# An eleven-slot ring for the first 88 expert value rows, with their sums and weight turns four steps later

## The diff under test

The first 88 of the `v` rows of tile 0 go round eleven slots; the three new ones lie in buffers that the later tiles use, at that time idle. The sums of these 22 groups, and the three weight turns that belong to them, come four ticks later in TensorE's list, and the row that the sum frees is eleven back in place of eight. From row 88 on, the ring has eight slots and the sums their old ticks, so that groups 21 and 22 are both summed at tick 125. The number of gathers, matmuls and bytes is the same.

```diff
+LONG_RING, LONG, LATER = RING + 3, 88, 4
...
+def slot_of_v(i):
+
+    return i % LONG_RING if i < LONG else i % RING
...
+def former_v(i):
+
+    return next((k for k in range(i - 1, -1, -1) if slot_of_v(k) == slot_of_v(i)), None)
...
 def tick_of_sum(n, i):
 
-    return n * UNIT + 4 * i + 3 + LEAD
+    return n * UNIT + 4 * i + 3 + LEAD + (LATER if 8 * n + i < LONG // 4 else 0)
...
-        at(n * UNIT + LEAD).insert(0, ("spread", n))
+        at(n * UNIT + LEAD + (LATER if UNIT * n < LONG else 0)).insert(0, ("spread", n))
...
+        more_v = [hT_all[:, 2560:3584], hT_all[:, 3584:4608], vb[:, 2:4, :].rearrange("p t d -> p (t d)")]
...
-                if i >= RING:
-                    pool.wait_ge(v_free, (i - RING) // 4 + 1)
+                if former_v(i) is not None:
+                    pool.wait_ge(v_free, former_v(i) // 4 + 1)
                 nc.gpsimd.indirect_dma_start(
-                    v_ring[:, i % RING, :], None, peer_v,
+                    v_rows(i), None, peer_v,
...
+            sums_at = {}
+            for n in range(UNITS):
+                for i in range(8):
+                    sums_at.setdefault(tick_of_sum(n, i), []).append((n, i))
...
-                if tick >= LEAD + 3 and (tick - LEAD) % 4 == 3 and tick < SPLIT + LEAD:
-                    expert_sums(*divmod((tick - LEAD) // 4, 8))
+                for n, i in sums_at.get(tick, ()):
+                    expert_sums(n, i)
```

More of the change, by code:

```diff
@@ L152, with turn_of_v @@
 assert list(COLLECTED) == sorted(range(TILES), key=lambda t: gathers_of_tile(t)[-1])
+def slot_of_v(i):
+    return i % LONG_RING if i < LONG else i % RING
+def former_v(i):
+    return next((k for k in range(i - 1, -1, -1) if slot_of_v(k) == slot_of_v(i)), None)
+def turn_of_v(i):
+    return sum(slot_of_v(k) == slot_of_v(i) for k in range(i + 1))
 def tick_of_sum(n, i):
-    return n * UNIT + 4 * i + 3 + LEAD
+    return n * UNIT + 4 * i + 3 + LEAD + (LATER if 8 * n + i < LONG // 4 else 0)
 def branches(part):
@@ L632, in layer @@
         u_landed = [sem(f"u_landed{i}") for i in range(RING)]
-        v_landed = [sem(f"v_landed{i}") for i in range(RING)]
+        v_landed = [sem(f"v_landed{i}") for i in range(LONG_RING)]
         u_free = sem("u_free")
@@ L666, in piece_ap, with v_rows @@
             return w_ring[:, slot_of[pieces[w]], 0:length]
+        def v_rows(i):
+            slot = slot_of_v(i)
+            return v_ring[:, slot, :] if slot < RING else more_v[slot - RING]
         def x_of(t):
@@ L820, in gather_v @@
                     used(pool, ("places_t", n))
-                if i >= RING:
-                    pool.wait_ge(v_free, (i - RING) // 4 + 1)
+                if former_v(i) is not None:
+                    pool.wait_ge(v_free, former_v(i) // 4 + 1)
                 nc.gpsimd.indirect_dma_start(
-                    v_ring[:, i % RING, :], None, peer_v,
-                    bass.IndirectOffsetOnAxis(idx_v[:, n % 2, j:j + 1], 0)).then_inc(v_landed[i % RING], 16)
+                    v_rows(i), None, peer_v,
+                    bass.IndirectOffsetOnAxis(idx_v[:, n % 2, j:j + 1], 0)).then_inc(v_landed[slot_of_v(i)], 16)
             def gather_row(m):
@@ L1175, in expert_sums @@
                 for c in range(4):
-                    pe.wait_ge(v_landed[(4 * q + c) % RING], 16 * ((4 * q + c) // RING + 1))
+                    pe.wait_ge(v_landed[slot_of_v(4 * q + c)], 16 * turn_of_v(4 * q + c))
                 for half in range(2):
@@ L1181, in expert_sums @@
                                               spread[:, P * i + 32 * c:P * i + 32 * c + 32],
-                                              v_ring[:, (4 * q + c) % RING, 512 * half:512 * half + 512],
+                                              v_rows(4 * q + c)[:, 512 * half:512 * half + 512],
                                               start=(n == mine[0] and i == 0 and c < strips),
```

## The program it belongs to

```python
def peer_ffn(h, w_pq, sub_keys, u, v):
    ...
    s_top, i_top = lax.top_k(s, PEER_TOPK)
    ...
    best, sel = lax.top_k(cand.reshape(n, PEER_HEADS, PEER_TOPK * PEER_TOPK), PEER_TOPK)
    expert = jnp.take_along_axis(cand_idx.reshape(n, PEER_HEADS, -1), sel, axis=-1)
    gate = jax.nn.softmax(best, axis=-1)
    ...
    def block(args):
        xb, eb, gb = args
        a = jnp.einsum('nd,ned->ne', xb, jnp.take(u, eb, axis=0))
        act = jax.nn.gelu(a, approximate=False) * gb
        return jnp.einsum('ne,ned->nd', act, jnp.take(v, eb, axis=0))
```

## Where the time went without the edit

| what | value |
|---|---|
| time, median of 3 (lowest, highest) | 1956.26 us (1952.49, 1966.86) |
| the profiled execution, its span | 1953.97 us, 1952.0 us |
| TensorE matmuls busy | 1573.3 us, 81% of the span |
| VectorE busy | 1150.6 us, 59% |
| GpSimd busy | 858.0 us, 44% |
| ScalarE busy | 606.4 us, 31% |
| DMA traffic | 725.42 MB, mean 372 GB/s |
| of it gathered (the software queue) | 604.04 MB |

### Its profile

How to read it: one execution, slowest core, us unless ns; L and a number is a source line. 1 busy time by engine, 2 the same in 40 slices (tenths; PEclk the granted TensorE clock), 3 DMA queues, 4 the chain that set the end, 5 groups by cost and what they waited for, 6 DMA issues and landing times. The chain is left out here.

```text
span 1952.0 us, 19963 instructions
## 1 busy us (share of the span) xinstructions
PE 1573.3 (81%) x6293; PEld 872.4 (45%) x6293; DVE 1150.6 (59%) x3134; ACT 606.4 (31%) x1674; POOL 858.0 (44%) x937
## 2 busy tenths in 40 slices
PE   7988678888786878888988769977687777877786
PEld 4546555557553556555555545522232223322222
DVE  2228864555556666656655585355676777667744
ACT  2421232331121122233422021222454435444443
POOL 0003444435465664655565556544443333433331
PEclk9999787889997988979989879999899999999999
DMA  9557898789999998998989999999999999999996
GB/s 341 206 213 302 324 350 339 261 312 373 400 411 382 379 411 297 410 375 299 404 342 411 410 398 411 383 408 419 410 420 422 422 422 421 421 422 421 422 421 272
DMA packets 150584, 725.42 MB, mean 372 GB/s; under 512 B 17841, under 2 KB 19121, under 8 KB 105425
## 3 DMA queue, kind: packets, MB, share of 16 engines
q0 software_dynamic: 129024, 604.04, 77.7%
q1 hardware_dynamic: 19056, 117.55, 15.4%
q10 hardware_dynamic: 2400, 2.58, 0.4%
HBM read 719.16 MB, written 5.00 MB: 371 GB/s over the span
## 5 line engine op out<-in xcount | busy, mean ns | idle before, releaser
L823 POOL DMA_INDIRECT ring<-in_peer_v,idx_v x320 | 303.8, 949 | 373.7 <-PE summed L1180 227.5
L1880 DVE SCALAR_TENSOR_TENSOR ring<-ring,h_psum 128x1024 f32<-128x1024 f32 x256 | 307.4, 1217 | 202.3 <-DMA ring<-in_peer_uv,idx_u 186.8
L838 POOL DMA_INDIRECT ring<-in_peer_uv,idx_u x256 | 242.9, 949 | 394.1 <-PE bank L1198 190.7
L1869 DVE SCALAR_TENSOR_TENSOR ring<-ring,h_psum 128x1024 f32<-128x1024 f32 x320 | 380.4, 1213 | 55.1 <-DMA ring<-in_peer_u,idx_u 41.0
L813 POOL DMA_INDIRECT ring<-in_peer_u,idx_u x320 | 303.4, 948 | 148.2 <-issue 80.4
L1198 PE MATMUL bank<-ring,hT 128*128 128x512 f32 x512 | 249.7, 628 | 75.7 <-ACT hT L1459 69.8
L1198 PE MATMUL summed<-ring,hT 128*128 128x512 f32 x512 | 251.4, 628 | 68.8 <-ACT hT L1459 68.6
L1180 PE MATMUL summed<-ring,spread 128*32 128x512 f32 x1280 | 215.9, 689 | 75.1 <-DMA ring<-in_peer_v,idx_v 59.8
L1198 PEld LDWEIGHTS bank<-ring,hT 128*128 128x128 f32 x512 | 93.6, 195 | 229.6 <-ACT hT L1459 134.2
L1198 PEld LDWEIGHTS summed<-ring,hT 128*128 128x128 f32 x512 | 92.9, 195 | 227.4 <-ACT hT L1459 147.7
L1456 ACT ACTIVATE dots_sb<-dots_sb 128x1 f32<-128x1 f32 x256 | 51.9, 203 | 391.3 <-DVE ring L1880 389.9
(11 more groups left out here) (243 smaller groups left out, 1721.3 us busy)
## 6 DMA issues: line engine op xcount, KB each, us to landing
w_ring<-in_w_pq SPq DMA_DIRECT2D x24, 1152.0 KB
w_ring<-in_w_proj SPq DMA_DIRECT2D x24, 1024.0 KB
w_ring<-in_w_gate SPq DMA_DIRECT2D x24, 1024.0 KB
w_ring<-in_w_z SPq DMA_DIRECT2D x12, 1024.0 KB
w_ring<-in_w_out SPq DMA_DIRECT2D x12, 1024.0 KB
ring<-in_peer_u,idx_u POOLq DMA_INDIRECT x320
ring<-in_peer_v,idx_v POOLq DMA_INDIRECT x320
ring<-in_peer_uv,idx_u POOLq DMA_INDIRECT x256, 13.9
```

The source lines that it names most:

```text
L823: nc.gpsimd.indirect_dma_start(v_ring[:, i % RING, :], None, peer_v, bass.IndirectOffsetOnAxis(idx_v[:, n % 2, j:j + 1], 0)).then_inc(v_la ...
L838: nc.gpsimd.indirect_dma_start(uv_ring[:, slot, :], None, peer_uv, bass.IndirectOffsetOnAxis(idx_u[:, g % 2, j:j + 1], 0)).then_inc(row_la ...
L1869: nc.vector.scalar_tensor_tensor(u, u, 1.0, h_psum[:], ALU.mult, ALU.mult, accum_out=dots_sb[:, g % 2, j:j + 1]).then_inc(u_free, 1)
L1880: nc.vector.scalar_tensor_tensor(u, u, 1.0, h_psum[:], ALU.mult, ALU.mult, accum_out=dots_sb[:, g % 2, j:j + 1]).then_inc(row_dotted, 1)
```

## On the chip

Run time stayed within half a per cent, up by 0.27%.

The changed kernel takes 1967.31 us (median of 42 runs, 1957.11 to 1982.27), the kernel before 1961.9 us in the same series (1947.57 to 1972.9): 1.0027 times as long, 95% interval 1.0015 to 1.004. It is 5.4 us slower, a small loss that is clear of the noise.

A forecast was written before the change was run, and what follows sets the result against it. TensorE was taken to set the pace from 230 to 470 us and the DMA from 470 to 620 us. A quarter of 24 us of waits, 6 us, off 1956 us gave 1950 us, 8 in 10 between 1936 and 1964.

The forecast's parts named there:

- what bounds each stretch: 230 to 470 us: TensorE sets the pace, busy 202 of 240 us; 470 to 620 us: DMA share 1.01, TensorE waits.
- the gathers go out at nearly the old times: 230 to 470 us: GpSimd held four steps ahead, not five, but TensorE reaches each step about 5 us earlier.
- a quarter of the 24 us of waits for `v` rows: 470 to 620 us: TensorE's waits for `v` rows, up to 24 us, shrink; a quarter, 6 us, comes off the time.
- the way to a slower end: Three later weight turns: VectorE's dots and front work come later, TensorE loses a step of about 4 us at each; 1968 us.

## Looking back

### Why the prediction was wrong

It said 1950 us, 6 us or 0.3% less than the 1956 us then known, within 1936 to 1964 us, and 0.82 for a change of under 1%. The change is under 1%, but to the other side: 1.0027 of before (1.0015 to 1.004), 1967.31 us against 1961.9 us in the longer series. That series also put the kernel before 5.6 us above the three runs that the range was built on, so part of the miss in microseconds is the base; the miss in sign is not.

**The main cause** is that the sums and weight turns come four steps later, which takes back the slack of the three new slots and more. With the eleven slots alone, sums and turns at their old steps, the kernel took 0.9974 of before (0.9945 to 1.0002): the delay costs about half a per cent, some 10 us. Waiting for sums held GpSimd 105.1 us between 229 and 604 us before, 5.7 us with the slots alone (VectorE's dots held it there), and 127.6 us with slots and delay. In profiled executions the DMA moved 317, 334 and 300 GB/s in these three kernels from 230 to 470 us, while TensorE set the pace and the DMA had time left. That work not given to the DMA there comes back as time in the later stretches where it is full is argued: in the traced pair the delay of the gathers lasted to about 848 us and then went for the most part in a stretch in which the granted clock of the execution before was 0.52.

**Right: what bounds each stretch.** It was said that TensorE paces the work from 230 to 470 us and the DMA the work from 470 to 620 us. The DMA share was 0.82 and 1.02 in the changed kernel, 0.85 and 1.01 before.

**Wrong: "the gathers go out at nearly the old times", since TensorE reaches each step one group of sums, about 5 us, earlier.** This is the step that failed. A group of sums is 1.92 us at full clock, not 5, and TensorE did not get ahead by even that: in the traced pair, aligned ahead of the change, it reached the step of the first delayed sum 5.3 us later than before, and the fifteen next steps with a sum 0.1 to 6.1 us later. Ahead of that sum two waits stand in its list that before did not have: 2.73 us in an attention group just ahead of the moved turn, and 4.77 us in the projection behind it. GpSimd's next gathers hang on that sum, and those of steps 58 to 101 came 6.8 us late on average. With the slots alone they came 13.6 us early. That the sum had filled the time in which ScalarE finishes what the next front matmul needs fits the 2.73 us but is not shown: with the slots alone and the sum at its old step TensorE waited 1.61 us at the same place.

**Wrong: a quarter of the 24 us of waits for `v` rows comes back as time.** These waits fell from 24.0 to about 11 us. But the DMA was full (1.02), and VectorE's waits for `u` rows grew from 9.4 to 14.9 us; its dots came late, and TensorE waited 13.3 us, not 3.2, for a norm that stands behind the dots. Together TensorE's two waits came to 24.4 us where they had been 27.2. A wait on a full DMA, taken away from one reader, went for the most part to the other.

**Half right: the way to a slower end.** It was priced at 1968 us, 12 us over the base, by one step lost at each of three weight turns. That the median came out at 1967.31 us is luck: the base was 5.6 us higher in that series, and the loss was 5.4 us, not 12. VectorE falling behind so that TensorE waits did occur, in one place (11.16 us up to 566 us), behind missing `u` rows and not at a turn. What shows at a turn is another wait: the moved first turn takes one of the four rotating PSUM banks between an attention group and a projection, the projection then waits 4.77 us until ScalarE has read the scores, and with the turn in a bank outside the rotation this wait was gone. Putting the first turn alone back gave 0.9997 of before in one series and 1.0024 in another, against 1.0027 and 1.0050 for the change; with the sums three steps later in both, side by side, it moved 1.0069 to 1.0032. So the first turn is about 0.3%, or half of the delay's cost, and the evidence for that share is thinner than for the whole. That the bank is its whole price is not shown: with the turn in its own bank the kernel took 1.0019 (0.9998 to 1.004).

**Open.** That GpSimd is held four steps ahead in place of five does not by itself account for the rest: with the sums three steps later it is held five ahead again, and the kernel took 1.0069. With the first turn back in both, run side by side, three steps took 1.0032 and four 0.9997. Where a sum stands among the front work must count as well, and this was not taken apart. Nor is the way from late gathers to the end shown: in single traces, the gathers of steps 58 to 101 were 15.3 us late with the turn in another bank of the rotation, and that kernel took 1.0027, but 9.6 us late with the sums three steps later, at 1.0069.

### What to carry to other kernels

A deeper ring helps by the steps between the release of a slot and the gather that needs it. Here, delaying the consumer by four steps to use three more slots gave all of it back. So count the producer's lead in steps before and after, and do not stop there: a lead of five steps was slower here than one of four, and the steps of TensorE's list are not equally long. Moving a small job in an in-order list shifts a rotation of buffers: look at what the next job's buffer still waits for. In a stretch where the transfers are full, a wait taken from one reader can go to another; ask what brings the bytes earlier.

### What the hardware showed that was not expected

The projection behind the moved first turn took 5.21 us where it took 3.67 us before, on top of its wait of 4.77 us, because TensorE's clock was low. But the clock had fallen ahead of that wait. In the changed kernel (the last three columns are granted clock, DMA share and GB/s):

```profile
266.00:269.00 3.00, 0.45 (x2) 0.10 (x2) 2.21 (x8) 0.83 (x3) 1.08 (x2) 0.97 0.95 354
269.00:271.00 2.00, 1.82 (x14) 1.37 (x14) 0.32 (x1) 1.71 (x5) 0.95 (x1) 0.50 1.05 432
271.00:276.00 5.00, 0.23 (x9) 0.12 (x5) 4.33 (x23) 2.58 (x8) 0.00 (x0) 0.50 1.00 419
276.00:279.00 3.00, 3.00 (x7) 2.46 (x8) 1.98 (x8) 0.94 (x6) 0.00 (x0) 0.50 0.78 305
279.00:282.00 3.00, 3.00 (x16) 2.06 (x14) 0.33 (x1) 0.38 (x1) 0.00 (x0) 0.99 0.00 0
```

TensorE was busy 0.45 of the 3 us from 266 us on, in the wait of 2.73 us ahead of the turn, and from 269 us the granted clock is 0.50, the level of 1.2 GHz. It stays there through the projection's wait (from 271 to 276 us) and for three more microseconds of work. The Trainium skill, "TensorE: Matmul & The Clock Gate", section "What's actually happening", names the two levels of 1.2 and 2.4 GHz and says that the throttled one is the default, which activity releases; by that rule the 0.50 is the lower level, and these rows agree. The 1.54 us by which the projection was slower are therefore not the price of its own wait alone: with the turn in a bank of its own that wait was gone, the granted clock was 0.50 from 270 to 274 us all the same, and the projection took 5.13 us.

Such falls also differ from execution to execution of the same kernel: with the first turn back, the granted clock from 835 to 850 us was 0.97 in one traced execution and 0.50 in another. In the traced pair, 5.6 of the 7.4 us by which the gathers were late vanished at the place of such a fall, the 0.52 of the kernel before at 845 us. One pair of spans could not have told the size of this change.
